# A hybrid attention block: first unit in halves, paired maps, split gate sums, late row chunks, twelve raw buffers, own units moved

## The edit

The first key unit and its activations are loaded, split and multiplied in two halves, and the warming products fall from four to three. The two maps of a pair of differential heads are issued together, each on its half of the contraction rows. The gate sums (`f_sum`) use high and low parts in fp32r instead of float32. Row chunks 4 to 7 are loaded as pairs during `z`, into the places of chunks 0 to 3. `raw` has 12 buffers, half of the buffers under `h` come free inside the fourth key block, and loads choose buffers by one rule. Seven own units move from behind the last key block to before it.

```diff
-RAWS = 10
+RAWS = 12
+ROWS_KEPT = 4
-OWN_BESIDE = ((0, 0, 0, 0, 0, 0, 0, 1), (3, 4, 4, 4, 3, 3, 3, 3), (4, 3, 3, 3, 3, 4, 3, 3), (3, 3, 4, 3, 3, 3, 3, 3))
-LAST_KEYS = ((0, ("k_sums", 3, 0)), (2, ("k_sums", 3, 1)), (0, ("combine", 5)), (1, ("rows", KV_UNITS - 1)),
-             (0, ("k_scale",)), (10, ("k_turn", 3, 0)), (0, ("k_turn", 3, 1)), (0, ("k_turn", 3, 2)),
-             (0, ("k_turn", 3, 3)), (0, ("scores", 10)), (1, ("scores", 11)), (0, ("combine", 6)), (2, ("combine", 7)))
+OWN_BESIDE = ((0, 0, 0, 0, 0, 0, 0, 1), (3, 4, 4, 4, 4, 4, 4, 4), (4, 4, 4, 4, 3, 3, 3, 3), (4, 3, 3, 3, 3, 4, 3, 3))
+LAST_KEYS = ((0, ("k_sums", 3, 0)), (2, ("k_sums", 3, 1)), (0, ("combine", 5)), (0, ("k_scale",)),
+             (5, ("k_turn", 3, 0)), (0, ("k_turn", 3, 1)), (0, ("k_turn", 3, 2)), (0, ("k_turn", 3, 3)),
+             (0, ("scores", 10)), (1, ("scores", 11)), (0, ("combine", 6)), (1, ("combine", 7)))
...
-            if p in (4, 5, 7, 8):
-                at.append(("scores", 4 * g + {4: 0, 5: 1, 7: 2, 8: 3}[p]))
+            if p in (4, 7):
+                at += [("scores", 4 * g + 2 * (p // 7) + m) for m in range(2)]
...
-        if b == KV_BLOCKS - 1 and u > 0:
+        if b == KV_BLOCKS - 1 and 0 < u <= ROWS_KEPT:
             steps.append(("rows", u - 1))
...
         steps.append(("z", i))
+        if i % 2 == 1 and ROWS_KEPT + i // 2 < KV_UNITS:
+            steps.append(("rows", ROWS_KEPT + i // 2))
...
-FREES_RAW = [LAST_KV] * UNDER_RING + [("z", 2 * (i // 2) + 1) for i in range(UNDER_H)] + [LAST_TILE] * UNDER_K
+FREES_RAW = ([LAST_KV] * UNDER_RING
+             + [("z", 2 * (KV_UNITS - ROWS_KEPT + i // 2) + 1) for i in range(2 * ROWS_KEPT)]
+             + [("kv", KV_BLOCKS - 1, i // 2) for i in range(2 * ROWS_KEPT, UNDER_H)] + [LAST_TILE] * UNDER_K)
...
+    frees = {RAWS + i: step for i, step in enumerate(FREES_RAW)}
+    at = {slot: STEP_AT[frees[slot]] if slot in frees else -1 for slot in range(RAWS + MORE_RAWS)}
+    last, kept = {}, []
+    for n, item in enumerate(ITEMS):
+        width = 2 if item[0] == "pair" else 1
+        slot = min(range(0, RAWS + MORE_RAWS, width), key=lambda s: (max(at[s], at[s + width - 1]), s))
...
-WARMING = 4
+WARMING = 3
...
         def row_chunk(part, c):
-            return h[:, c, part]
+            return h[:, c % ROWS_KEPT, part]
...
             sp.dma_start(cols[:, :], columns).then_inc(cols_loaded, 16)
+            first = (("x", 0), x_tiles[0], half_x_loaded), (("kv", 0, 0), stream[0], half_kv_loaded)
+            for item, source, half_loaded in first:
+                sp.dma_start(raw_of(item)[:, 0:N], source[:, 0:N]).then_inc(half_loaded, 16)
+            for item, source, _ in first:
+                sp.dma_start(raw_of(item)[:, N:W], source[:, N:W]).then_inc(loaded(item)[0], 16)
...
             def f_sum(step):
                 bank = open_scratch(step)
-                pe.wait_ge(f_ready, 2)
+                pe.wait_ge(tri_ready, 1)
+                pe.wait_ge(f_ready, 1)
                 for t in range(TB):
-                    last = nc.tensor.matmul(bank[0:F_ROWS, P * t:S], log_f[:, t], tri[:, 0:S - P * t], start=(t == 0),
-                                            stop=(t == TB - 1))
+                    for part in (HIGH, LOW):
+                        last = nc.tensor.matmul(bank[0:F_ROWS, P * t:S], log_f[:, part, t], tri[:, 0:S - P * t],
+                                                start=(t == 0 and part == HIGH), stop=(t == TB - 1 and part == LOW))
...
             def scores(step):
                 i = step[1]
                 bank = open_scratch(step)
+                if i < H and i % 2 == 0:
+                    return
                 if i < H:
-                    n, part = i // 2, (upper, lower)[i % 2]
+                    n, first = i // 2, ("scores", i - 1)
                     wait_all(pe, kept(("q_turn", 0)), kept(("k_turn", n // 2, 2 * (n % 2) + 1)))
                     for a, rows in enumerate((upper, lower)):
-                        last = nc.tensor.matmul(bank[rows, :], q_diff[part, 2 * n + a], k_t[part, 2 * (n % 2) + a],
-                                                start=True, stop=True)
+                        head, keys = q_diff[:, 2 * n + a], k_t[:, 2 * (n % 2) + a]
+                        one = nc.tensor.matmul(scratch_of(first)[rows, :], head[upper], keys[upper], start=True, stop=True)
+                        last = nc.tensor.matmul(bank[rows, :], head[lower], keys[lower], start=True, stop=True)
+                    one.then_inc(filled_of(first), 1)
```

More of the change, by code:

```diff
@@ L39 @@
 C_COLS = 39
-K_IDENT, K_FOLD, K_ONES, K_TRI, K_DIST, K_MASK, K_HALF = 0, 128, 256, 384, 896, 1408, 1920
-K_SLOPE, K_PICK = 1922, 1926
-K_COLS = 1934
+K_IDENT, K_FOLD, K_DIST, K_MASK, K_HALF = 0, 128, 256, 768, 1280
+K_SLOPE, K_PICK = 1282, 1286
+K_COLS = 1294
 KV_UNITS = DT // KU
@@ L184, in order_of_loads @@
                 items += ([("x", key[2])] if key[1] == 0 else []) + [key]
-        elif step[0] in ("stat", "rows") or step[0] == "own" and step[1] <= LAST_GATE:
+        elif (step[0] == "stat" or step[0] == "rows" and step[1] < ROWS_KEPT
+              or step[0] == "own" and step[1] <= LAST_GATE):
             items.append(step)
+        elif step[0] == "rows" and step[1] % 2 == 0:
+            items.append(("pair", step, ("rows", step[1] + 1)))
         elif step[0] in ("own", "v") and step[2] % 2 == 0:
@@ L218, in slots_of_loads @@
 def slots_of_loads():
[L221 to L235, removed]
+    frees = {RAWS + i: step for i, step in enumerate(FREES_RAW)}
[4 more added lines that the diff above has]
+        slot = min(range(0, RAWS + MORE_RAWS, width), key=lambda s: (max(at[s], at[s + width - 1]), s))
+        taken = range(slot, slot + width)
+        assert item[0] in ("x", "kv") or max(at[s] for s in taken) < STEP_AT[item[1] if width == 2 else item]
+        kept.append((slot, sorted({last[s] for s in taken if s in last}),
+                     sorted({frees.pop(s) for s in taken if s in frees}, key=STEP_AT.get)))
+        for s in taken:
+            last[s], at[s] = n, used_up(item)
     return kept
@@ L274, in maps_of, with build @@
     return (8, HD // 2) if g < 2 else (4, HD)
-def build(nc, stream, pairs, x_tiles, x_rows, x_chunks, own_x, own_rows, columns, consts, w_forget, b_forget, b_gate, out):
+def build(nc, stream, pairs, x_tiles, x_rows, x_chunks, own_x, own_rows, columns, consts, triangle, w_forget,
+          b_forget, b_gate, out):
     with ExitStack() as ctx:
@@ L297, in build @@
         row_max, row_sum, row_inv = sb("row_max", [P, 2]), sb("row_sum", [P, 2]), sb("row_inv", [P, 2])
[L298 to L303, removed]
+        f_bias = sb("f_bias", [P, H])
+        f_parts = sb("f_parts", [F_ROWS, S], F32R)
+        pick = sb("pick", [F_ROWS, 2, T], F32R)
         with ExitStack() as first:
@@ L316, in build @@
                 wf_raw, wf_st = sb("wf_raw", [P, DT, H], F32, early), sb("wf_st", [P, DT, 2 * H], F32R, early)
+                f_two, f_rows = sb("f_two", [P, TB, 2 * H], F32, early), sb("f_rows", [2 * H, S], F32, early)
+                f_z, f_min, f_abs = (sb(name, [P, TB, H], F32, early) for name in ("f_z", "f_min", "f_abs"))
+                tri_raw, tri = sb("tri_raw", [P, S], F32, early), sb("tri", [P, S], F32R, early)
+                log_f = sb("log_f", [P, 2, TB, F_ROWS], F32R, early)
             p_lo, p_hi = sb("p_lo", [P, P_COLS], F32R, first), sb("p_hi", [P, P_COLS], F32R, first)
@@ L326, in build @@
             u_st = sb("u_st", [P, FF // P, T], F32, second)
-        ident, fold, ones = const[:, K_IDENT:K_IDENT + P], const[:, K_FOLD:K_FOLD + P], const[:, K_ONES:K_ONES + P]
-        tri = const[:, K_TRI:K_TRI + S]
+        ident, fold = const[:, K_IDENT:K_IDENT + P], const[:, K_FOLD:K_FOLD + P]
+        ones = tri_raw[:, P:2 * P]
         dist, fox_mask = const[:, K_DIST:K_DIST + S], const[:, K_MASK:K_MASK + S]
@@ L346, in build @@
         x_hi, x_lo, rows_hi, rows_lo, squared = map(sem, "x_hi x_lo rows_hi rows_lo squared".split())
+        half_x_loaded, half_kv_loaded, half_hi, half_lo = map(
+            sem, "half_x_loaded half_kv_loaded half_hi half_lo".split())
         own_ready, own_squared, q_zeroed = map(sem, "own_ready own_squared q_zeroed".split())
@@ L349, in build @@
         newton, stat_step = sem("newton"), sem("stat_step")
-        root_guessed, pool_newton, q_squared = map(sem, "root_guessed pool_newton q_squared".split())
+        root_guessed, pool_newton, q_squared, tri_ready = map(sem, "root_guessed pool_newton q_squared tri_ready".split())
         kv_kept, k_squared, k_summed, k_scaled = map(sem, "kv_kept k_squared k_summed k_scaled".split())
@@ L354, in build @@
         max_ready, exp_ready, comb_ready, probs_hi = map(sem, "max_ready exp_ready comb_ready probs_hi".split())
-        z_filled, z_kept = map(sem, "z_filled z_kept".split())
+        z_filled, z_kept, picked = map(sem, "z_filled z_kept picked".split())
```

(94 more changed lines are left out.)

## What the kernel has to compute

```python
h = rms_norm(x, norm_mix)
proj = h @ w_in          # qa, ka, va, qb, kb, vb (1024 columns each), 8 forget logits
# differential attention: 8 heads, two 64-wide maps each
p = softmax(q1 @ k1.T * scale + alibi) - lam * softmax(q2 @ k2.T * scale + alibi)
oa = rms_norm(p @ va, subln_diff) * (1 - lambda_init)
# forgetting attention: 8 heads of 128
F = cumsum(log_sigmoid(f_logit + b_forget))
ob = softmax(qb @ kb.T * scale + F[t] - F[s]) @ vb
gates = sigmoid(h @ w_gate + b_gate)
x = x + (g_diff * (oa @ w_branch_diff) + g_fox * (ob @ w_branch_fox)) @ w_out
x = x + relu(rms_norm(x, norm_mlp) @ w_mlp_up) ** 2 @ w_mlp_down
```

## Where the time went without the edit

| | us |
|---|---|
| median of 3 runs | 874.48 (874.27 to 893.64) |
| profiled execution, its own time | 881.56 |
| its span on the slowest core | 879.8 |
| TensorE busy (PE) | 722.0 (82%) |
| VectorE / ScalarE / GpSimd busy | 145.6 / 148.3 / 58.5 |
| weight queue, share of 16 engines | 91.8% of the span, 267.96 MB |

### Profiler output for the unedited kernel

The page is one execution under the profiler, slowest core; times in us unless marked ns, Lnnn a source line. Parts: engine busy times, 40 slices in busy tenths (PEclk is TensorE's granted clock), DMA queues, the critical chain, the costliest instruction groups (busy, mean ns, idle before and its releaser), DMA issues.

```text
span 879.8 us, 8293 instructions; the slowest of 8 cores (869.2 to 879.8 us)
## 1 busy us (share of the span) xinstructions
PE 722.0 (82%) x3502; PEld 352.9 (40%) x3502; DVE 145.6 (17%) x274; ACT 148.3 (17%) x248; POOL 58.5 (7%) x124
## 2 busy tenths in 40 slices
PE   8999999999999899999998666666665666656656
PEld 5875565565655358886332111111111111111111
DVE  4423223523544520001111000000000000000000
ACT  4651142233243432223000000000000000000000
POOL 0005012500130400000000000000000000000000
PEclk9999999999999999999999999999999999999999
DMA  8999676856799999999999999999999999999994
GB/s 272 331 318 322 199 262 192 282 192 215 241 283 300 309 335 337 332 318 295 332 339 338 339 330 336 340 337 336 334 332 336 341 340 340 325 339 339 341 320 163
DMA packets 48614, 268.50 MB, mean 305 GB/s; under 512 B 5696, under 2 KB 5824, under 8 KB 25920
## 3 DMA queue, kind: packets, MB, share of 16 engines
q1 hardware_dynamic: 48576, 267.96, 91.8%
HBM read 267.42 MB, written 0.52 MB: 305 GB/s over the span
## 4 chain that ended last, share of the span: by engine, by line
PE 50%; DMA 48%; DVE 1%; issue 0%; ACT 0%; SPq 0%
DMA raw_more<-in_pairs 30%; DMA raw<-in_pairs 16%; PE own_bank L1126 12%; PE kv_bank L1091 7%; PE kv_bank L1092 7%; PE kv_bank L1150 7%; PE kv_bank L1097 7%; PE scratch L1163 3%; PE kv_bank L1126 3%; DMA raw<-in_stream 2%; PE scratch L1178 1%; PE scratch L1236 1%; PE scratch L1202 1%; PE scratch L1256 0%; PE scratch L1245 0%
## 5 line engine op out<-in xcount | busy, mean ns | idle before, releaser
L1126 PE MATMUL own_bank<-raw,own_st 128*64 128x512 f32 x496 | 119.0, 609 | 16.1 <-DMA raw<-in_pairs 13.0
L1091 PE MATMUL kv_bank<-hi,h 128*128 128x512 f32 x256 | 103.4, 404 | 2.0 <-ACT hi L576 2.0
L1092 PE MATMUL kv_bank<-hi,h 128*128 128x512 f32 x256 | 100.9, 394 | 0.0
L1126 PE MATMUL kv_bank<-raw_more,own_st 128*64 128x512 f32 x216 | 52.7, 605 | 32.4 <-DMA raw_more<-in_pairs 32.4
L1126 PE MATMUL own_bank<-raw_more,u_st 128*64 128x512 f32 x176 | 46.7, 655 | 24.5 <-DMA raw_more<-in_pairs 24.5
L1126 PEld LDWEIGHTS own_bank<-raw,own_st 128*64 128x64 f32 x496 | 31.4, 136 | 84.4 <-issue 55.3
L1097 PE MATMUL kv_bank<-lo,h 128*128 128x512 f32 x256 | 63.2, 389 | 0.0
L1126 PE MATMUL kv_bank<-raw_more,u_st 128*64 128x512 f32 x176 | 42.6, 605 | 24.4 <-DMA raw_more<-in_pairs 24.4
L788 DVE TENSOR_TENSOR lo<-raw,hi 128x1024 fp32r<-128x1024 f32 x32 | 39.2, 1225 | 123.1 <-ACT hi L576 123.1
L1091 PEld LDWEIGHTS kv_bank<-hi,h 128*128 128x128 f32 x256 | 48.6, 190 | 24.9 <-issue 11.4
L1126 PE MATMUL own_bank<-raw_more,own_st 128*64 128x512 f32 x144 | 36.0, 616 | 20.8 <-DMA raw_more<-in_pairs 20.8
(11 more groups left out here) (203 smaller groups left out, 571.7 us busy)
## 6 DMA issues: line engine op xcount, KB each, us to landing
raw_more<-in_pairs SPq DMA_DIRECT2D x121, 1024.0 KB, 33.9
raw<-in_stream SPq DMA_DIRECT2D x128, 512.0 KB, 7.8
raw<-in_pairs SPq DMA_DIRECT2D x55, 1024.0 KB, 33.5
raw<-in_x_tiles SPq DMA_DIRECT2D x8, 512.0 KB, 12.4
raw<-in_x_rows SPq DMA_DIRECT2D x8, 512.0 KB, 13.0
raw<-in_x_chunks SPq DMA_DIRECT2D x8, 512.0 KB, 7.1
gates<-in_b_gate SPq DMA_DIRECT2D x2, 512.0 KB, 7.8
const<-in_consts SPq DMA_DIRECT2D x1, 967.0 KB, 15.0
```

Source lines behind the costliest of these rows:

```text
L1091: nc.tensor.matmul(kv_bank[t][:, :], h_tile(HIGH, k)[:, rows], high, start=(k == 0), stop=False)
L1092: nc.tensor.matmul(kv_bank[t][:, :], h_tile(LOW, k)[:, rows], high, start=False, stop=False)
L1126: done = nc.tensor.matmul(bank[rows, :], st[:, u], r[:, N * a:N * (a + 1)], start=(u == 0), stop=(u == units - 1))
```

## Timing with the edit

The edit saved 0.61% of the run time.

The changed kernel takes 871.45 us (median of 7 runs) against 875.36 us for the kernel before (7 runs): a ratio of 0.9939, 95% interval 0.9921 to 0.9957. By the ratio it gains about 5 us, 0.6%, where 14.5 us were forecast. The ratio leaves out runs in which a die was granted a lower TensorE clock than usual; five of the nine experiments ran on two chips where nearly all runs were such, and of these the traces are read, and times only where this is said.

What follows compares the result with a forecast made beforehand. Missing raw buffers bound the loads up to about 290 us; the end is set by bytes plus transfer time lost early. Terms sum to 16 us, less 1.5 us for side effects: 860 us forecast, range 851 to 869.

Steps and rivals of the forecast that it cites:

- 1.5 for side effects: 1.5 us taken off for fewer own units covering the last key chain and a fuller buffer pool during the value products.
- TensorE time saved later than that is worth nothing: After the early stretch without free raw buffers (to about 290 us), saved TensorE time was held to gain 0 us.
- The moved own units: Six more own units in the second and third key blocks each let 0.5 MB be fetched: about 3.6 us gained.
- The late row chunks: Fetched during the value products; if they and the thinner cover stall TensorE and paired maps fail, near 882 us.
- The two maps do overlap: Both maps of a head pair issued at once: if they overlap, half of 8.6 us of TensorE goes, 4.3 us.
- The gate sums fell: The changed gate sums were to give perhaps 1 us.
- The first unit begins: At the start, begun at 9.85 us after waiting for the whole split; halves and one warming product fewer give about 2 us.
- the two more buffers: Two more raw buffers put 1 MB more in flight, worth 3.1 us at 336 GB/s.
- and of the buffers under `h`: Half of h free already inside the fourth key block ends the idle transfer time there earlier: 2 us.

## Looking back

### Why the prediction was too high

The prediction held that until some 290 us the loads stand still for lack of buffers, that later only the bytes count, and that a sum of 16 us, less 1.5 for side effects, would be gained. Measured were about 5 us, a ratio of 0.9939 (0.9921 to 0.9957).

**The main cause: most of the bytes gained early were given back, because the loads run out of buffers a second time, and the own units that were moved to gain bytes made this stage begin 5.2 us later than without the move.** The later stage is `z` (the probabilities times `x`) and `v` (that times the value weights), from about 320 to 410 us. On one core, 6.0 MB more were fetched from 90 to 330 us and 4.1 MB fewer from 330 to 420 us; the DMA share there fell from 0.98 to 0.85 with TensorE busy throughout. A `z` and a `v` step with 5.6 us of TensorE free 1 MB, and the queue could bring 1.9 MB in that time (5.6 us x 340 GB/s). The 280 GB/s measured lie between the two rates, as `z` frees buffers under `h` too. The kernel before came to this stretch with loads still under way that kept the transfers busy; in the changed one they had landed, and the next ones waited for `z` and `v`. With a third of `z` left out, about 19 us of TensorE, the changed kernel became 8.7 us faster and the kernel before 3.9 us.

**The step that failed** is "TensorE time saved later than that is worth nothing", with the 1.5 us taken off for a fuller pool and a thinner cover: both effects were named, and priced far too low. In the changed kernel the time at which `z` begins and its speed set the end. The term of the sum that it spoiled is that of the moved own units.

**The moved own units were forecast to gain 3.6 us; they cost 6.1 us.** With these units put back behind the last key block the changed kernel took 873.67 instead of 879.75 us. This swing of 9.7 us is about the whole shortfall on that chip, 14.5 us forecast less 5.7 measured. The sum counted 0.6 us gained for each of six of the seven units, for more bytes fetched early. But the same units are used before `z` either way, so when the pool limits during `z`, using them earlier buys no room there; while behind the last key block seven of them cost only 1.7 us, since TensorE otherwise waits there for the norm of the last keys (1.9 to 3.5 us on the eight cores), and the 16 transposes behind the wait took 3.1 instead of 2.1 us in the mean, on one core at a granted clock of 0.50 instead of 1.00. `z` began 5.2 us later with the move, 3.4 us of that by these two. With the units early in two blocks and put back behind the last keys at the expense of the fourth block, this wait was gone, but TensorE waited 5.0 us at another place, and the four cores that can be compared were not faster (870.9 to 878.6 us; the changed kernel's cores on another chip 869.2 to 876.8 us); whether the early place has a price of its own stays open.

**The late row chunks are not the cause.** The changed kernel loads half of the row chunks during `z`, and the load queue waited 14.7 us for their split on the slowest core. With all of them loaded early again the DMA share of 330 to 420 us stayed at 0.85 to 0.88 on the four cores that can be compared, which were 4.2 us faster than the kernel before, against 5.2 us for the same cores of the changed kernel on another chip.

**What held.** The two maps do overlap: 8.61 us of TensorE became 4.36, the 4.3 us forecast. The Trainium skill, in "TensorE: Matmul & The Clock Gate", Part 3 (Packing small matmuls — row/col tiling), says that small matmuls addressed to different tiles of the array run concurrently; the trace agrees, four of them start within 20 ns. The gate sums fell from 2.3 to 1.4 us, 0.9 of the 1 us forecast. The first unit begins 1.3 us earlier in the mean of the cores (2 us forecast). With the units late, the rest of the change is worth 11.8 us (885.45 to 873.67 us), against 12.4 us in the sum without the units' 3.6. That these are close may be luck, as some bytes are given back there too (DMA share of 330 to 420 us 0.94 to 0.96). The prices of the two more buffers and of the buffers under `h` were not measured one by one.

### What to carry to other kernels

Transfer time gained early is kept only if no later stage lets the pool run full: at each stage compare the time in which TensorE frees a buffer with the time in which the queue fills one, and carry the change in buffered bytes through all stages, not only the first. Work that fills a wait is worth its place: before moving it forward, look at what the engine would wait for without it.

### What the runs showed of the hardware

Halving the first loads brought the first half little earlier. Issued at 1.65 us on core 2, the 256 KB half of the first weights landed 8.7 us later, where the whole 512 KB had taken 7.5 us on that core before. Over the eight cores the halves took 5.5 to 8.7 us (mean 6.5) and the whole 6.1 to 9.3 us (mean 7.2), and on three cores the half took longer. These are one execution of each kernel.

Behind a wait TensorE can run slower too. In the changed kernel on the second chip core 0 waited 3.46 us at a granted clock that had been 0.99 to 1.00; behind the wait it was 0.50, the lower of its two levels (1.2 GHz), and 16 transposes took 3.65 us; where own units filled the wait it was 1.00 (2.4 GHz), and they took 2.00 us. This was not so on every core: on two of the eight, behind waits of 1.9 and 2.1 us, the transposes took 1.97 us.
